# The first normalisation of a two-layer backbone made on the turned tokens: its roots spread by TensorE, its modulation pieces in four places, one polynomial on GpSimd

## The chip, the core and the metric

The kernel runs on one core of one Trainium2 chip. The metric is the device time of one execution in microseconds (us); lower is better. The times given are the median of three runs with the lowest and the highest.

## The reference, cut to what matters

Two layers are computed over 1024 latent tokens and 256 context tokens of width 1024. What the change touches is the start: the modulation of the first layer and its first norm.

```python
def rmsnorm(x, g):
    xf = x.astype(jnp.float32)
    y = xf * lax.rsqrt(jnp.mean(xf * xf, axis=-1, keepdims=True) + EPS)
    return (y * g.astype(jnp.float32)).astype(x.dtype)

def modulate(x, g, shift, scale):
    return rmsnorm(x, g) * (1 + scale) + shift
...
        mod = jnp.split((jax.nn.silu(c) @ ada_w[i] + ada_b[i])[:, None, :], N_MOD, axis=-1)
        h = modulate(x, norm_mix[i], mod[0], mod[1])
...
            lat, cx = even_mixer(h, hc, w_in_ab[j], ...)     # z = h @ w_in
...
    log_a = -LRU_C * jax.nn.softplus(-lam.astype(jnp.float32)) * r
```

Behind it come attention, a short convolution, an output projection, a mixture of 32 experts, and the second layer (pooling, a recurrent scan, experts again). None of that is touched.

## The kernel before, in words

`first_layer` runs `prologue` and then `even_projections`; each is a block with a program for each engine, and at a block's end all engines meet at a barrier. So what the prologue costs is the time at which its last engine reaches that barrier.

The prologue (lines 343 to 542) has these strands, which run beside each other and are ordered by semaphores alone:

- **SP** issues the loads in this order: ten tiles of x and ctx (128 tokens each, 512 KB, line 446), the four pieces of `ada_w` that the first norm needs (2 MB each, line 566), the first three weight tiles `w_ab` (512 KB each, lines 342 and 339), and a store of the first 512 turned tokens (`save_x`, 2 MB, line 681). The four pieces have three places (`ada_open` with 3), so the load of the last one waits until TensorE has used the first.
- **TensorE** (PE) turns each x tile by eight 128x128 transposes into PSUM (`x_turn`, line 465), later turns the normalised rows in the same way (`normed_turn`, line 475), and between those turns multiplies the pieces by silu(c) (`ada_pe`, line 581, behind the tiles 2, 5, 9, and the last piece after it). `ada_turn` (line 598) turns the one resulting row, and `keep_running` (line 247, multiplications whose result is not used) fills the rest.
- **ScalarE** (ACT) sums the squares of each x tile (line 426), makes one square root for all ten tiles (line 429), silu (line 433) and an exponential (line 435), and copies half of the second turns from PSUM (line 439). `ada_row_out` (line 589) copies the modulation row.
- **VectorE** (DVE) copies the turned x from PSUM to `xT` (line 504), makes the reciprocal of the roots (line 515), scales the rows of x in place (line 519), copies the other half of the second turns to `hn` (line 523). Then come 25 chained operations on 128x8 numbers that make `decay`, a softplus by a polynomial (lines 526 to 538), and `ada_finish` (lines 614 to 621), which writes `mods` and `gain`.

`even_projections` reads `hn`, `gain` and `mods`; VectorE and ScalarE split h into two parts there, and the multiplications of line 806 to 808 follow them. For token chunk c (512, 512, 256 tokens) VectorE's low part waits for the store of `xT` (`s_saved[c]`), whose place it takes over. `decay` is first read in the second layer.

Of the kernel before, what the change touches and what calls it, by code (L numbers as in the profile page):

```python
# [14 lines left out]
P = 128  # L15
# [196 lines left out]
class Program:  # L212
# [131 lines left out]
    def prologue(self):  # L344
        nc = self.nc
        with ExitStack() as ctx:
# [13 lines left out]
            s_ss, s_var, s_std, s_rstd = (self.sem(ctx, "s_" + n) for n in ("ss", "var", "std", "rstd"))  # L360
            s_nx, s_np, s_na, s_nd = (self.sem(ctx, "s_" + n) for n in ("nx", "np", "na", "nd"))
            s_dve = self.sem(ctx, "s_dve")
            s_l, s_act = self.sem(ctx, "s_l"), self.sem(ctx, "s_act")
# [3 lines left out]
            ADA_BEHIND = (2, 5, 9)  # L367

            def wait_turn_read(eng, g):

                if g < 2 * NT:
                    eng.wait_ge(s_te, g + 1)
                else:
                    eng.wait_ge(s_nd if g % 2 else s_na, (g - 2 * NT) // 2 + 1)
# [9 lines left out]
            def _(act):  # L384
# [51 lines left out]

                for t in range(NT):
                    act.wait_ge(s_np, 2 * t + 1)
                    act.activation(half_of(hn, 2 * t), turned(2 * NT + 2 * t), ACT.Copy).then_inc(s_na, 1)
                self.ada_row_out(act, ada, 0)  # L440

            @block.sync
            def _(sp):
                for t in range(NT):
                    src = self.i["x"][0, t * P:(t + 1) * P, :] if t < LT else self.i["ctx"][0, (t - LT) * P:(t - LT + 1) * P, :]
                    sp.dma_start(xin[:, t, :], src).then_inc(s_x[t], 16)
                for h in range(NA):
                    self.ada_load(sp, ada, h)
                for m in range(3):
                    self.load_even(sp, m)  # L450
                sp.wait_ge(s_te, 2 * NT)
                self.save_x(sp, 0)

            @block.tensor
            def _(pe):
                pe.wait_ge(s_const, 16)

                def x_turn(n):
# [3 lines left out]
                    if n >= NPT:  # L462
                        wait_turn_read(pe, n - NPT)
# [5 lines left out]
                def normed_turn(n):  # L469
                    t, half = n // 2, n % 2  # L470
                    g = 2 * NT + n
                    pe.wait_ge(s_nx, t + 1)
                    wait_turn_read(pe, g - NPT)
                    for k in range(4):
                        ins = pe.transpose(pt[g % NPT][:, k * P:(k + 1) * P],
                                           xin[:, t, (4 * half + k) * P:(4 * half + k + 1) * P], self.c("ident"))
                    ins.then_inc(s_np, 1)

                for t in range(NT):
                    x_turn(2 * t)  # L480
                    x_turn(2 * t + 1)
                    if t == ROWS_BEHIND:
                        pe.wait_ge(s_rows, N_LOAD[0])
                        for i in range(2):
                            n = min(P, N_ROWS - i * P)
                            pe.transpose(pr[:, i * P:i * P + n], rows[i][0:n, :], self.c("ident", n, n)).then_inc(s_rt, 1)
                pe.wait_ge(s_silu, 2)
                for t in range(NT):
                    normed_turn(2 * t)
                    normed_turn(2 * t + 1)  # L490
                    if t in ADA_BEHIND:
                        self.ada_pe(pe, ada, ADA_BEHIND.index(t))
                self.ada_pe(pe, ada, NA - 1)
                self.ada_turn(pe, ada, 0)
                self.keep_running(pe, pr[:], 4)

            @block.vector
            def _(dve):
                link = Chain(dve, s_dve)
                dve.memset(self.silu[:], 0.0).then_inc(ada["zero"], 1)  # L500
                L = self.cols[:, ROW["lru_lambda"]:ROW["lru_lambda"] + 2 * BR]
                for n in range(2 * NT):
                    dve.wait_ge(s_tp, n + 1)
                    dve.tensor_copy(half_of(self.xT, n), turned(n)).then_inc(s_te, 1)
                    if n == 2 * ROWS_BEHIND + 1:
# [6 lines left out]
                dve.wait_ge(s_ss, NT)  # L512
                dve.tensor_scalar(stat[:, 1, :], stat[:, 0, :], 1.0 / D, EPS, ALU.mult, ALU.add).then_inc(s_var, 1)
                dve.wait_ge(s_std, 1)
                dve.reciprocal(stat[:, 3, :], stat[:, 2, :]).then_inc(s_rstd, 1)
                dve.wait_ge(s_rstd, 1)
                for t in range(NT + 2):
                    if t < NT:
                        dve.tensor_scalar(xin[:, t, :], xin[:, t, :], stat[:, 3, t:t + 1], None, ALU.mult).then_inc(s_nx, 1)
                    if t >= 2:  # L520
                        n = 2 * (t - 2) + 1
                        dve.wait_ge(s_np, n + 1)
# [2437 lines left out]
```

## Time and profile before

| | us |
|---|---|
| median of 3 runs | 2343.88 |
| lowest, highest | 2340.59, 2344.8 |
| span of the profiled execution | 2340.7 |
| prologue: start to the first TensorE work behind its barrier | 49.37 |
| mean granted TensorE clock of the span | 0.964 |

The span runs from the first to the last instruction of the one execution that was profiled; the times of the runs hold what little lies around it too, and none of them is marked as that execution's own. TensorE is busy 92% of the span, VectorE 41%, ScalarE 33%, GpSimd 8%. The prologue is 2% of it: the timeline of each engine from 0 to 50 us is the view to read, since a share over the whole span says nothing on it.

### The profile page before, as it was taken

How to read it: one execution, taken by the hardware profiler on the slowest of the kernel's cores; microseconds unless marked ns; L12 is line 12 of the kernel's file. 1: busy time of each engine (PE TensorE's matmuls, PEld its weight loads, DVE VectorE, ACT ScalarE, POOL GpSimd, SP SyncE). 2: the span in 40 equal slices, each digit the busy share in tenths (PEclk: the TensorE clock that was granted, in tenths of full speed). 3: DMA queues.
4: the chain of work that ended last, by engine and by line, in shares of the span. 5: the costliest groups of instructions: out<-in, count | busy, mean ns of one | idle time of the engine just before them, and what ended most of it. 6: DMA issues, size and time to landing. Idle time of an engine off the chain costs nothing. (4 is left out here: it accounts for less than half of the span.)

```text
span 2340.7 us, 33433 instructions
## 1 busy us (share of the span) xinstructions
PE 2160.9 (92%) x14090; PEld 1203.8 (51%) x14090; DVE 970.1 (41%) x1477; ACT 765.2 (33%) x1154; POOL 178.3 (8%) x126
## 2 busy tenths in 40 slices
PE   7999989989997999999999789898989999998875
PEld 5788876546663555555555344445843333332222
DVE  6333326656235445444454454666462111111113
ACT  5411005544133434444344256564231010100001
POOL 0010000000000000000000303550000000000002
PEclk9999999999998999999999999999999999999987
DMA  9201117026629999999999801001158999999996
GB/s 355 59 28 37 37 46 322 1 82 243 225 79 348 425 419 427 427 426 424 427 427 385 276 10 36 27 10 36 36 192 367 425 419 413 422 426 426 426 427 247
DMA packets 147673, 601.00 MB, mean 257 GB/s; under 512 B 25060, under 2 KB 61632, under 8 KB 122560
## 3 DMA queue, kind: packets, MB, share of 16 engines
q1 hardware_dynamic: 117824, 520.67, 55.4%
q0 software_dynamic: 11952, 43.52, 4.8%
q10 hardware_dynamic: 17744, 34.62, 4.0%
q8 instruction: 115, 1.88, 0.3%
q14 instruction: 38, 0.31, 0.0%
HBM read 537.43 MB, written 61.34 MB: 256 GB/s over the span
## 5 line engine op out<-in xcount | busy, mean ns | idle before, releaser
L2038 PE MATMUL ph<-w,x_t 128*32 128x512 f32 x4352 | 498.2, 611 | 33.3 <-DMA w<-in_exp_w 32.2
L2038 PEld LDWEIGHTS ph<-w,x_t 128*32 128x32 f32 x4352 | 142.1, 112 | 334.7 <-issue 330.5
L2273 DVE TENSOR_TENSOR hidden<-hidden,ph 64x512 f32<-64x512 f32 x68 | 73.8, 1085 | 441.7 <-ACT hidden L2191 440.8
L2075 PE MATMUL py<-w,g_t 128*32 128x512 f32 x2176 | 247.2, 594 | 2.4 <-DVE g_t L2283 1.3
L2191 ACT ACTIVATE hidden<-ph 64x512 f32<-64x512 f32 x68 | 40.2, 591 | 570.1 <-PE ph L2038 570.1
L2264 DVE TENSOR_TENSOR w_low<-w,w_high 128x1024 fp32r<-128x1024 f32 x156 | 180.5, 1219 | 13.0 <-ACT w_high L2177 12.8
L2548 PE MATMUL z<-hT,w_cd 128*128 128x512 f32 (+1 forms) x448 | 183.5, 566 | 0.0
L1624 POOL DMA_INDIRECT x_rows<-h_tokens,index x47 | 44.4, 945 | 1668.2 <-PE px L2022 926.8
L806 PE MATMUL z<-h_high,w_hi 128*128 128x512 f32 (+1 forms) x432 | 159.6, 370 | 3.9 <-DVE h_low L901 3.5
L2177 ACT ACTIVATE w_high<-w 128x1024 fp32r<-128x1024 f32 x156 | 152.1, 1048 | 19.5 <-PE ph L2048 15.5
L807 PE MATMUL z<-h_low,w_hi 128*128 128x512 f32 (+1 forms) x432 | 155.7, 360 | 0.0
L808 PE MATMUL z<-h_high,w_lo 128*128 128x512 f32 (+1 forms) x432 | 155.7, 360 | 0.0
L2075 PEld LDWEIGHTS py<-w,g_t 128*32 128x32 f32 x2176 | 67.2, 110 | 144.2 <-issue 142.6
L2548 PEld LDWEIGHTS z<-hT,w_cd 128*128 128x128 f32 x448 | 85.0, 192 | 90.1 <-issue 88.1
L1439 PE MATMUL z<-Y_high,w_o_hi 128*128 128x512 f32 (+1 forms) x320 | 121.8, 380 | 6.9 <-DVE Y_low L1497 4.2
L1441 PE MATMUL z<-Y_high,w_o_lo 128*128 128x512 f32 (+1 forms) x320 | 118.4, 370 | 0.0
L1440 PE MATMUL z<-Y_low,w_o_hi 128*128 128x512 f32 (+1 forms) x320 | 118.4, 370 | 0.0
L806 PEld LDWEIGHTS z<-h_high,w_hi 128*128 128x128 f32 x432 | 83.2, 193 | 21.4 <-DVE h_low L901 6.2
L807 PEld LDWEIGHTS z<-h_low,w_hi 128*128 128x128 f32 x432 | 83.1, 192 | 12.4 <-issue 1.2
L808 PEld LDWEIGHTS z<-h_high,w_lo 128*128 128x128 f32 x432 | 83.2, 192 | 12.2
L1153 DVE CUSTOM_DVE_ANT_0 scores<-s_pair,band,minus_sink 128x640 f32<-128x640 f32 (+1 forms) x80 | 61.1, 801 | 45.1 <-PE s_pair L1079 45.0
L1439 PEld LDWEIGHTS z<-Y_high,w_o_hi 128*128 128x128 f32 x320 | 60.7, 190 | 30.7 <-issue 9.7
(372 smaller groups left out, 2979.8 us busy)
## 6 DMA issues: line engine op xcount, KB each, us to landing
w<-in_exp_w SPq DMA_DIRECT2D x192, 2048.0 KB, 23.5
ada_raw<-in_ada_w SPq DMA_DIRECT2D x13, 2048.0 KB, 8.9
y_slots<-y_rows ACTq DMA_DIRECT2D x136, 128.0 KB, 9.7
w<-in_ada_w SPq DMA_DIRECT2D x8, 2048.0 KB, 13.6
y_slots<-zero SPq DMA_DIRECT2D x29, 512.0 KB, 15.0
h_tokens<-h_rows ACTq DMA_DIRECT2D x18, 512.0 KB, 4.4
w_ab<-in_w_in_ab SPq DMA_DIRECT2D x14, 512.0 KB
y_slots<-y_rows ACTq DMA_DIRECT2D x26, 256.0 KB
```

Source lines behind the costliest of these rows:

```text
L806: pe.matmul(z[n % 2][:, 0:size], w_hi[:, m % 2, k, :], h_hi, start=(k == 0), stop=False)
L807: pe.matmul(z[n % 2][:, 0:size], w_hi[:, m % 2, k, :], h_lo, start=False, stop=False)
L808: ins = pe.matmul(z[n % 2][:, 0:size], w_lo[:, m % 2, k, :], h_hi, start=False, stop=(k == KT - 1))
L1439: pe.matmul(out, w_hi[:, k, slot(m)], Y_hi[:, k, own[c]], start=(k == 0), stop=False)
L1440: pe.matmul(out, w_hi[:, k, slot(m)], self.Y_lo[:, k, own[c]], start=False, stop=False)
L1441: ins = pe.matmul(out, w_lo[:, k, slot(m)], Y_hi[:, k, own[c]], start=False, stop=(k == 2 * BR - 1))
L2038: ins = pe.matmul(ph[row:row + UNIT, :], xt[:, k, at:at + UNIT], w13[place[u + n] % RING][:, half, k, :], start=(k == 0), stop=(k == KT - 1))
L2075: ins = pe.matmul(py[bufs[i][0]][row:row + UNIT, :], gt[:, k, n * UNIT:(n + 1) * UNIT], w2[place[u + n] % RING][:, k, half * 512:(half + 1 ...
L2177: act.activation(self.w_high[:, c % HI_RING, :].rearrange("p (a n) -> p a n", a=2), src, ACT.Copy).then_inc(s_hi, 1)
L2264: dve.tensor_tensor(low_part, whole, self.w_high[:, c % HI_RING, :].rearrange("p (a n) -> p a n", a=2).bitcast(F32), ALU.subtract).then_in ...
L2273: dve.tensor_tensor(hid[PAIR:P, :].rearrange("s (k q) -> s q k", k=FT), hid[0:PAIR, :].rearrange("s (q k) -> s q k", k=FT), ph[PAIR:P, :]. ...
L2548: ins = pe.matmul(z[n % 2][:, 0:size], w[:, m % NW, k, :], hT[:, k, at:at + size], start=(k == 0), stop=(k == KT - 1))
```

## The change

The norm is no longer made on rows. The squares are summed as before, but the roots are made for each token chunk (tiles 0 to 3, 4 to 7, 8 and 9) as soon as its squares are there; TensorE spreads the reciprocal roots over all partitions by transposes of a broadcast column (`spread`), and VectorE multiplies the turned x by them from PSUM (`normed`), straight into `hn`. The second turn of the rows, with its scaling and its twenty copies, is gone. The four pieces of `ada_w` have four places. A place that is not loaded yet serves as the target of the squares, so its load waits for the last square. SP stores the first turned chunk between the second piece and the third. TensorE multiplies 3, 3, 3, 3 and 1 times in `keep_running` around the pieces. Of the chain for `decay` VectorE keeps two operations; GpSimd does the other 25.

```diff
-            ada = self.ada_open(ctx, "ada0", 3, ADA_FIRST, [(0, len(ADA_FIRST))], [self.ada_first[:, i, :, :] for i in range(2)])
+            bc = [self.ps(ctx, "bc", [P, 512]), pt[0], pt[1]]
+            ada = self.ada_open(ctx, "ada0", NA, ADA_FIRST, [(0, NA)], [self.ada_first[:, i, :, :] for i in range(2)])
+            squares = [ada["raw"][NA - 1][:, 2 * n:2 * n + 2, :].rearrange("p a n -> p (a n)") for n in range(4)]
...
             @block.scalar
+                act.wait_ge(s_const, 16)
+                act.activation(stat[:, 2, 0:1], self.c("ones", 1), ACT.Sqrt)
                 for t in range(NT):
-                    act.wait_ge(s_x[t], 16)
-                    act.activation(hn[:].rearrange("p k t -> p (k t)")[:, t * D:(t + 1) * D], xin[:, t, :], ACT.Square,
-                                   accum_out=stat[:, 0, t:t + 1]).then_inc(s_ss, 1)
-                act.wait_ge(s_var, 1)
-                act.activation(stat[:, 2, :], stat[:, 1, :], ACT.Sqrt).then_inc(s_std, 1)
+                    square(t)
+                    if t == 4:
+                        root(0)
+                    if t == 8:
+                        root(1)
+                root(2)
...
-                for t in range(NT):
-                    act.wait_ge(s_np, 2 * t + 1)
-                    act.activation(half_of(hn, 2 * t), turned(2 * NT + 2 * t), ACT.Copy).then_inc(s_na, 1)
...
             @block.sync
-                for h in range(NA):
-                    self.ada_load(sp, ada, h)
-                for m in range(3):
+                self.ada_load(sp, ada, 0)
+                self.ada_load(sp, ada, 1)
+                sp.wait_ge(s_te, 2 * len(part[0]))
+                self.save_x(sp, 0)
+                self.ada_load(sp, ada, 2)
+                self.load_even(sp, 0)
+                sp.wait_ge(s_ss, NT)
+                self.ada_load(sp, ada, 3)
+                for m in range(1, 3):
                     self.load_even(sp, m)
-                sp.wait_ge(s_te, 2 * NT)
-                self.save_x(sp, 0)
...
             @block.tensor
+                def spread(c):
+                    pe.wait_ge(s_rstd, c + 1)
+                    if c:
+                        pe.wait_ge(s_te, 2 * NT)
+                    for i, t in enumerate(part[c]):
+                        ins = pe.transpose(bc[c][:, i * P:(i + 1) * P], stat[:, 3, t:t + 1].to_broadcast([P, P]), self.c("ident"))
+                    ins.then_inc(s_bc, 1)
...
+                    if t == ROWS_BEHIND + 1:
+                        spread(0)
+                spread(1)
+                spread(2)
+                pe.wait_ge(s_cols, 1)
+                self.keep_running(pe, pr[:], 3)
                 pe.wait_ge(s_silu, 2)
-                for t in range(NT):
-                    normed_turn(2 * t)
-                    normed_turn(2 * t + 1)
-                    if t in ADA_BEHIND:
-                        self.ada_pe(pe, ada, ADA_BEHIND.index(t))
-                self.ada_pe(pe, ada, NA - 1)
+                for h in range(NA):
+                    if h:
+                        self.keep_running(pe, pr[:], 3)
+                    self.ada_pe(pe, ada, h)
                 self.ada_turn(pe, ada, 0)
-                self.keep_running(pe, pr[:], 4)
+                self.keep_running(pe, pr[:], 1)
...
             @block.vector
+                def normed(c, k):
+                    at, size = CHUNKS[c]
+                    dve.wait_ge(s_bc, c + 1)
+                    dve.wait_ge(s_te, 2 * part[c][-1] + 2)
+                    dve.tensor_tensor(hn[:, k, at:at + size], self.xT[:, k, at:at + size], bc[c][:, 0:size], ALU.mult).then_inc(s_hn, 1)
...
+            @block.gpsimd
+            def _(pool):
+                link = Chain(pool, s_pool)
+                pool.wait_ge(s_lr, 1)
+                link.step(pool.tensor_tensor(lam[:, 5, :], lam[:, 2, :], lam[:, 5, :], ALU.mult))
...
                 for s, sign in enumerate((-1.0, 1.0)):
-                    link.step(dve.tensor_scalar(self.decay[:, s, :], lam[:, 0, :], sign * LRU_C, None, ALU.mult))
+                    link.step(pool.tensor_scalar(self.decay[:, s, :], lam[:, 0, :], sign * LRU_C, None, ALU.mult))
```

On SP, the queue of the loads in the prologue and behind its barrier (`ada_first` and `ada_raw` are places of the `ada_w` pieces, `x_t_saved` is the store of turned tokens), as a piece of the difference:

```order
-L446 DMA xin<-in_x 128x1024 x8
-L446 DMA xin<-in_ctx 128x1024 x2
-L566 DMA ada_first<-in_ada_w 128x8x512 x2
-L566 DMA ada_raw<-in_ada_w 128x8x512
-L566 DMA ada_first<-in_ada_w 128x8x512 [waits ada0_used]
-L342 DMA w_ab<-in_w_in_ab 128x8x128 x2
...
+L450 DMA xin<-in_x 128x1024 x8
+L450 DMA xin<-in_ctx 128x1024 x2
+L601 DMA ada_first<-in_ada_w 128x8x512 x2
+L716 DMA x_t_saved<-xT 1024x1x512 [waits s_te]
+L601 DMA ada_raw<-in_ada_w 128x8x512
+L342 DMA w_ab<-in_w_in_ab 128x8x128
```

The store of the first chunk and one weight tile now stand ahead of the last piece's load; the row of that load, with its new wait, comes next:

```order
L601 DMA ada_raw<-in_ada_w 128x8x512 [waits s_ss]
L342 DMA w_ab<-in_w_in_ab 128x8x128
L339 DMA w_ab<-in_w_in_ab 128x8x64 x2
L346 UNCONDITIONAL_BRANCH
L780 UNCONDITIONAL_BRANCH [waits barrier_Pool_Activation_PE_DVE_SP_release]
L716 DMA x_t_saved<-xT 1024x1x512
```

The last piece now waits for the squares where it waited for a place, and two weight tiles follow it ahead of the barrier.

On TensorE, the end of the prologue after the change, from the spreading on (`bc` and `pt` take the spread roots, `pr` the unused products, `ada_rows_ps` the modulation row):

```order
L482 MATMUL pt<-const,x_stats 128x128 x6
L247 MATMUL pr<-const 128x512 x3
L616 MATMUL ada_rows_ps<-ada_first,silu_c 32x512 x8
L247 MATMUL pr<-const 128x512 x3
L616 MATMUL ada_rows_ps<-ada_first,silu_c 32x512 x8
L247 MATMUL pr<-const 128x512 x3
L616 MATMUL ada_rows_ps<-ada_raw,silu_c 32x512 x8
L247 MATMUL pr<-const 128x512 x3
L616 MATMUL ada_rows_ps<-ada_raw,silu_c 32x512 x8
L633 MATMUL ada_ps<-const,ada_row 128x32 x4
L247 MATMUL pr<-const 128x512
```

Before, 80 transposes stood around the four pieces and four unused multiplications at the end; now twelve unused multiplications stand ahead of the pieces and one at the end.

## Rows read from the trace of the kernel before

**Rows 1.** Timeline of PE in the prologue: start, us, line, operation, count [idle before]

```profile
24.25 5.38 PE L475 MATMUL pt<-const,xin 128*128 128x128 f32 x24 [5.27 <-ACT silu_c L433]
...
40.12 1.92 PE L581 MATMUL ada_rows_ps<-ada_raw,silu_c 128*32 128x512 f32 x16
41.86 1.90 PE L581 MATMUL ada_rows_ps<-ada_first,silu_c 128*32 128x512 f32 x16
44.48 1.08 PE L598 MATMUL ada_ps<-const,ada_row 128*128 128x32 f32 x8 [0.72 <-ACT ada_row L589]
45.39 3.68 PE L247 MATMUL pr<-const 128*128 128x512 f32 x8
49.37 2.81 PE L247 MATMUL z<-const 128*128 128x512 f32 x6 [0.30 <-PEq L346]
```

**Rows 2.** Timeline of DVE in the prologue and just behind its barrier

```profile
9.45 6.72 DVE L504 COPY xT<-pt 128x512 f32<-128x512 f32 x11 [0.16 <-PE pt L465]
...
16.99 3.67 DVE L504 COPY xT<-pt 128x512 f32<-128x512 f32 x6
...
40.83 0.16 DVE L526 TENSOR_SCALAR lam<-lam 128x8 f32<-128x8 f32 x1
...
46.08 0.15 DVE L540 TENSOR_SCALAR cols<-cols 128x1 f32<-128x1 f32 x1
46.27 0.19 DVE L614 TENSOR_TENSOR mods<-ada_ps,cols 128x32 f32<-128x32 f32 x1
...
46.70 0.17 DVE L621 TENSOR_TENSOR gain<-gain,cols 128x16 f32<-128x16 f32 x1
```

**Rows 3.** Timeline of ACT in the prologue

```profile
10.54 1.06 ACT L426 ACTIVATE hn<-xin 128x1024 f32<-128x1024 f32 x1
...
11.60 1.04 ACT L426 ACTIVATE hn<-xin 128x1024 f32<-128x1024 f32 x1
...
22.59 1.28 ACT L433 ACT_TABLE_LOAD   x1
23.88 0.32 ACT L433 ACTIVATE silu_c<-cols 128x8 f32<-128x8 f32 x2
...
43.83 0.60 ACT L589 ACTIVATE ada_row<-ada_rows_ps 128x512 f32<-128x512 f32 x1 [3.58 <-PE ada_rows_ps L581]
```

**Rows 4.** Timeline of SP, which issues the loads: start, us of issuing

```profile
14.22 5.25 SPq L566 DMA_DIRECT2D ada_raw<-in_ada_w  x1
31.84 0.37 SPq L566 DMA_DIRECT2D ada_first<-in_ada_w  x1
...
41.67 8.92 SPq L681 DMA_DIRECT2D x_t_saved<-xT  x3
```

**Rows 5.** Tile view of `ada_raw`, the third piece, 0 to 60 us

```profile
DMA to landing us min/median/max: 20.1/20.1/20.1
```

**Rows 6.** Tile view of `ada_first`, the three other pieces, 0 to 100 us

```profile
DMA to landing us min/median/max: 8.0/17.3/22.6
```

**Rows 7.** DMA view of 34 to 50 us: 40 slices of 0.4 us, rate in each

```profile
GB/s 358 404 399 410 410 410 410 410 410 389 384 379 338 328 293 289 289 291 291 292 305 257 246 258 212 220 261 309 397 404 410 410 410 410 410 410 410 410 410 287
```

**Rows 8.** Windows of 2 us: busy us of PE, PEld, DVE, ACT, POOL, then PEclk, DMA share, GB/s

```profile
24.00:26.00 2.00, 1.75 (x8) 1.75 (x9) 0.93 (x2) 1.97 (x5) 0.00 (x0) 0.50 1.05 389
...
30.00:32.00 2.00, 2.00 (x19) 0.54 (x12) 1.02 (x2) 0.00 (x0) 0.00 (x0) 0.95 1.05 401
```

**Rows 9.** Groups of DVE by form: turned x by a spread root, in the second layer

```profile
L2731 DVE TENSOR_TENSOR hT<-xT,pxg 128x512 f32<-128x512 f32 x16 | 9.9, 680 | 3.0 <-PE pxg L2489 3.0
```

**Rows 10.** Timeline of POOL in the second layer: pairs of 128x8 products

```profile
1471.85 0.48 POOL L2865 TENSOR_TENSOR pool<-pool,const 128x8 f32<-128x8 f32 x2
1472.41 2.34 POOL L2866 TENSOR_TENSOR pool<-pool 128x1024 f32<-128x1024 f32 x1
...
1569.46 1.76 POOL L2865 TENSOR_TENSOR pool<-pool,const 128x8 f32<-128x8 f32 x2
```

**Rows 11.** Timeline of DVE at the same two times

```profile
1472.52 3.58 DVE L2790 TENSOR_TENSOR lru<-lru 128x1283 f32<-128x1283 f32 x1 [3.38 <-ACT lru L2622]
...
1568.22 2.35 DVE L2797 TENSOR_TENSOR_SCAN lru<-lru 128x1024 f32<-128x1024 f32 x1
```

More of the change, by code:

```diff
@@ L359, in prologue @@
             s_rt, s_tp, s_te = self.sem(ctx, "s_rt"), self.sem(ctx, "s_tp"), self.sem(ctx, "s_te")
[L360 to L363, printed above, removed]
+            s_ss, s_var, s_std, s_rstd, s_bc, s_hn = (self.sem(ctx, "s_" + n) for n in ("ss", "var", "std", "rstd", "bc", "hn"))
+            s_dve, s_pool = self.sem(ctx, "s_dve"), self.sem(ctx, "s_pool")
+            s_l, s_act, s_lr = self.sem(ctx, "s_l"), self.sem(ctx, "s_act"), self.sem(ctx, "s_lr")
             block = ctx.enter_context(nc.Block())
@@ L366, in prologue @@
             ROWS_BEHIND = 6
[L367 to L374, printed above, removed]
+            part = [range(at // P, (at + size) // P) for at, size in CHUNKS]
+            of_chunk = [slice(r[0], r[-1] + 1) for r in part]
             def half_of(tile, n):
@@ L499, in _, with variance, inverse @@
                 link = Chain(dve, s_dve)
+                def variance(c):
+                    dve.wait_ge(s_ss, part[c][-1] + 1)
+                    dve.tensor_scalar(stat[:, 1, of_chunk[c]], stat[:, 0, of_chunk[c]], 1.0 / D, EPS, ALU.mult, ALU.add).then_inc(s_var, 1)
+                def inverse(c):
+                    dve.wait_ge(s_std, c + 1)
+                    dve.reciprocal(stat[:, 3, of_chunk[c]], stat[:, 2, of_chunk[c]]).then_inc(s_rstd, 1)
+                def normed(c, k):
[3 more added lines that the diff above has]
+                    dve.tensor_tensor(hn[:, k, at:at + size], self.xT[:, k, at:at + size], bc[c][:, 0:size], ALU.mult).then_inc(s_hn, 1)
                 dve.memset(self.silu[:], 0.0).then_inc(ada["zero"], 1)
@@ L511, in _ @@
                         dve.tensor_copy(lam[:, 1, :], lam[:, 3, :]).then_inc(s_l, 1)
[L512 to L522, printed above, removed]
-                        dve.tensor_copy(half_of(hn, n), turned(2 * NT + n)).then_inc(s_nd, 1)
@@ L534, in _ @@
-                link.step(dve.tensor_tensor(lam[:, 7, :], lam[:, 7, :], lam[:, 5, :], ALU.mult))
-                link.step(dve.tensor_scalar(lam[:, 0, :], lam[:, 0, :], 0.0, None, ALU.max))
-                link.step(dve.scalar_tensor_tensor(lam[:, 0, :], lam[:, 7, :], 2.0, lam[:, 0, :], ALU.mult, ALU.add))
+                    if n == 18:
+                        variance(1)
+                inverse(1)
+                for k in range(KT // 2):
+                    normed(0, k)
+                variance(2)
@@ new lines, in _ @@
+                inverse(2)
+                for k in range(KT // 2, KT):
+                    normed(0, k)
+                for c in (1, 2):
+                    for k in range(KT):
+                        normed(c, k)
+                        if c == 1 and k == 3:
+                            dve.wait_ge(s_act, 1)
+                            link.step(dve.tensor_scalar(lam[:, 4, :], lam[:, 2, :], 2.0, None, ALU.add))
+                            dve.reciprocal(lam[:, 5, :], lam[:, 4, :]).then_inc(s_lr, 1)
@@ new lines, in _ @@
+                link.step(dve.tensor_scalar(self.param("q_norm"), self.param("q_norm"), -(HD ** -0.5), None, ALU.mult))
+                dve.wait_ge(s_hn, len(CHUNKS) * KT)
+                self.ada_finish(dve, ada, 0)
+            @block.gpsimd
[3 more added lines that the diff above has]
+                link.step(pool.tensor_tensor(lam[:, 5, :], lam[:, 2, :], lam[:, 5, :], ALU.mult))
+                link.step(pool.tensor_tensor(lam[:, 6, :], lam[:, 5, :], lam[:, 5, :], ALU.mult))
+                link.step(pool.memset(lam[:, 7, :], 1.0 / 17))
+                for n in range(7, -1, -1):
+                    link.step(pool.tensor_tensor(lam[:, 7, :], lam[:, 7, :], lam[:, 6, :], ALU.mult))
+                    link.step(pool.tensor_scalar(lam[:, 7, :], lam[:, 7, :], 1.0 / (2 * n + 1), None, ALU.add))
+                link.step(pool.tensor_tensor(lam[:, 7, :], lam[:, 7, :], lam[:, 5, :], ALU.mult))
+                link.step(pool.tensor_scalar(lam[:, 0, :], lam[:, 0, :], 0.0, None, ALU.max))
+                link.step(pool.tensor_scalar(lam[:, 7, :], lam[:, 7, :], 2.0, None, ALU.mult))
+                link.step(pool.tensor_tensor(lam[:, 0, :], lam[:, 7, :], lam[:, 0, :], ALU.add))
```

33 lines of the change are left out of this document (13 added, 20 removed).

## The prediction

> **What bounds the kernel now.** The change lies in the first 50 us of a span of 2340.7 us, so the shares of the whole span are no help; I read the timelines of the engines in the prologue first, then when its loads land, then the rate of the DMA engines.
>
> The timelines show who comes last to the barrier. On TensorE the last piece of modulation starts at 41.86, its row is turned at 44.48, unused multiplications run from 45.39 to 49.07, and behind the barrier it starts again at 49.37 [rows 1]. VectorE is done at 46.87: it spends 40.83 to 46.23 on the chain for the decay and the gain of q, and 0.6 us more on the modulation [rows 2]. So the barrier waits for TensorE, 2.2 us longer than for VectorE. Ahead of that TensorE goes from second turns to pieces without a long gap, after an idle time of 5.27 us until silu at 24.2 [rows 1, 3].
>
> The loads show what would come next if that were shorter. The third piece is issued at 14.22 and lands 20.1 us later, at 34.3 [rows 4, 5]; the fourth is issued at 31.84, when its place comes free, and lands 8.0 us later, at 39.8 [rows 4, 6]. The issue at 14.22 takes 5.25 us because the queue is full [rows 4]: the DMA engines have never been idle since x. From 34 us they give 380 to 410 GB/s until the fourth piece is in, some 290 and then 250 GB/s for the weight tiles with their short rows, and 410 GB/s for the store [rows 7]. Before the change the fourth piece lands 2.0 us ahead of its use. **The margin of the prologue against its loads is 2 us, not more.**
>
> **The change part by part.**
>
> *The second turn and its copies.* Gone are 80 transposes on TensorE, ten scalings and ten copies on VectorE, ten copies on ScalarE. In their place come ten transposes and 24 products. A product of 512 columns takes 0.68 us [rows 9], with copies of the same size, 0.69 us long, following each other every 0.61 us (11 in 6.72) [rows 2]; I take 0.60 and 0.35 for 256 columns (estimate: half and the same overhead), so 16 x 0.60 + 8 x 0.35 = 12.4 us. When do they start? A square takes 1.04 us [rows 3]; the root's small warming operation ahead puts the fourth square's end at 10.54 + 0.21 + 4 x 1.04 = 14.9, and VectorE, which would be there at 13.8 (its tenth copy), stands 1.2 us, with the copies queued behind it and TensorE's turns behind those. Five small operations of some 0.2 us are also among the copies. The copies, done at 20.66 before [rows 2], end at about 23.0; the products end at 23.0 + 12.4 + 1.1 (the last chunk's root, two operations for the decay) = 36.5. All of this hides as long as the fourth piece comes later than that, which it does: cost and gain nothing.
>
> *The silu.* ScalarE's second root waits for VectorE's 19th copy (22.3), the last square ends at 23.7, the last root at 26.0, and after a table load of 1.28 us and 0.32 us silu is there at 27.6, 3.4 later than now [rows 3]. The pieces on TensorE start later by that, beside loads that come later still.
>
> *The order of the loads.* This is the term of the sum. The third piece would land at 34.3 with nothing put ahead of it. Now the store (128 x 8 x 512 numbers, 2.1 MB) goes first: 5.1 us at 410 GB/s. Then the third piece lands at 39.4. One weight tile (0.52 MB) at 290 GB/s takes 1.8 us, the fourth piece 5.3 us at 395 GB/s: **it lands at 34.3 + 5.1 + 1.8 + 5.3 = 46.5**, against 39.8 now. That it has a place of its own gains it nothing: its old wait for the place cost the load 39.8 - 34.3 - 5.3 = 0.2 us. Its new wait, for the tenth square at 23.7, is over long before the queue gets to it. Bounds: 5.4 us for the store at the 385 GB/s of other slices and 5.5 for the piece give 47.0; if a store went beside the loads and cost them nothing, 41.4. I take 46.5, since in rows 7 a store alone fills the engines.
>
> The Trainium skill, DMA: Bandwidth & Descriptors, section Specifications, gives 358 GB/s as what the HBM leaves to one core. By it the store would take 5.9 us and the prologue would end 0.8 us later than by my sum. Rows 7 show 410 GB/s for the store, so the measurement decides.
>
> *TensorE ahead of the fourth piece.* The spreads end at about 27.0. An unused multiplication takes 0.92 us at the full clock (four in 3.68) [rows 1], a piece 1.74 us (41.86 - 40.12) [rows 1]. In the gap up to 24.25 the granted clock falls to 0.50 of full (1.2 GHz) and is back by 30 to 32 us [rows 8]; TensorE has the same gap here. With three multiplications at half speed, 27.0 + 5.5 + 3 x (1.74 + 2.76) = 46.0, at full speed 43.2. So TensorE would reach the fourth piece at 43.2 to 46.0 if it were there; the load is later by at least 0.5 us.
>
> *From the fourth piece to the barrier.* Its start to the row on ScalarE takes 1.97 us, to the turn 2.62, to the end of the turn 3.53 [rows 1, 3]. Then one unused multiplication, 0.92 us, where four took 3.68, makes 4.45; VectorE needs 0.7 us after the turn, 4.25, as the decay is off its path. With the 0.30 us of the barrier the next block starts 4.75 us after the fourth piece, not 7.51.
>
> *The decay on GpSimd.* 25 chained steps, from about 31.5, when VectorE has done its two. A pair of 128x8 products takes 0.48 us with VectorE idle and 1.76 us with VectorE at work on SBUF [rows 10, 11]. Here VectorE's products read one operand from PSUM and end at 36.5, so I take the near end, 0.28 us a step with the 0.08 us up to the next operation [rows 10], (0.48 + 0.08) / 2: done at 38.5, 12 us ahead of the barrier; cost nothing.
>
> **The sum.** The next block starts at 46.5 + 4.75 = 51.25 us, against 49.37: **1.9 us later** (at 47.0: 2.4; with TensorE as the bound at 46.0: 1.4). Behind the barrier nothing is gained back: the store that is done early was not waited for in the old order, and the second and third stores follow the barrier as before. The profiled span lies 3.2 us below the median of the runs; I add the difference to the median: 2343.9 + 1.9 = **2345.8**. About 0.2% (4.7 us) is what a measurement of this kernel tells from no change, so the forecast is: no difference that can be told.
>
> **The rivals.**
>
> *The store goes beside the loads.* Then the fourth piece lands at 41.4 and TensorE's own order decides, 43.2 to 46.0; the next block starts at 48.0 to 50.8, 1.4 us earlier to 1.4 later: 2342.5 to 2345.3. For it: store and load have different directions, and no stretch here shows both at once in a full queue. Against it: 410 GB/s is reached by either alone.
>
> *GpSimd comes last.* This ends on the slow side. It decides from (50.95 - 31.5) / 25 = 0.78 us a step on. At the far end, (1.76 + 0.08) / 2 = 0.92, the chain ends at 31.5 + 23.0 = 54.5, the block starts at 54.8: 5.4 us later, 2349.3. For it: two of the steps' kinds alternate, and GpSimd is at work for the first time in the execution. Against it: its dear pair stood beside a busy VectorE [rows 11]. The Trainium skill, GPSIMD Engine Reference, section Instruction dispatch, adds about 6 us for the first call of freshly loaded code; by that the chain would end at 44.5, still ahead of the barrier, and no run here shows such a load.
>
> *The early end.* Gone are the 2.2 us by which TensorE keeps the barrier waiting now, and the decay's 5.2 us on VectorE; a reader who follows the engines alone gets 44 us for the prologue, 5 us less: 2338.9. Against it: it needs the fourth piece at 39.5, ahead even of its landing now, and TensorE at its fourth piece at 39.5, where it is not ready before 43.2.
>
> **How the numbers follow.** Loads in order: 70 in 100. Store beside the loads: 14. GpSimd last: 8. The early end, or a gain behind the barrier that I don't see: 5. Something slower that I don't see: 3. The first two lie within 0.2%, less a few in 100 where the runs themselves scatter by 2 us to either side: same 0.81, faster 0.06, slower 0.13. The range takes the second rival's 2342.5 and the sum's 2346.3 with that scatter, and reaches to GpSimd's 2349.3: 2341.0 to 2349.5.
>
> **What would show it.** In the changed profile: the fourth piece's multiplications start at 46 to 47 us after a wait for its load; the third piece's at 41; the store lands between the second and third piece; the products on VectorE end before 40, and VectorE then stands idle; GpSimd's steps take 0.3 us; the next block starts at 51. I would be wrong if the fourth piece lands before 43, if GpSimd's last step is the last thing ahead of the barrier, or if the stretch from the barrier to the first projections gets shorter than it is.

## The result, and the profile after

The changed kernel takes 2352.2 us in the median, against 2344.8 for the kernel before on the same chip: ratio 1.0046, with an interval of 1.0032 to 1.006. Measured again beside the last experiments it is 1.0040 (1.0025 to 1.0056). By these ratios it is slower by 9.4 to 10.8 us; the medians differ by less, 7.4 us and then 9.0. The forecast of no difference is wrong either way. The profiled execution has a span of 2348.6 us, against 2340.7.

The prologue went as forecast. TensorE's timeline there, of the changed kernel (start, us, line, what, how many, and the idle time ahead of it with what ended it):

```profile
29.63 1.92 PE L616 MATMUL ada_rows_ps<-ada_first,silu_c 128*32 128x512 f32 x16
...
39.66 1.92 PE L616 MATMUL ada_rows_ps<-ada_raw,silu_c 128*32 128x512 f32 x16 [0.70 <-DMA ada_raw<-in_ada_w]
41.52 2.84 PE L247 MATMUL pr<-const 128*128 128x512 f32 x6
46.31 1.92 PE L616 MATMUL ada_rows_ps<-ada_raw,silu_c 128*32 128x512 f32 x16 [1.96 <-DMA ada_raw<-in_ada_w]
48.95 1.08 PE L633 MATMUL ada_ps<-const,ada_row 128*128 128x32 f32 x8 [0.72 <-ACT ada_row L624]
49.87 1.10 PE L247 MATMUL pr<-const 128*128 128x512 f32 x2
51.33 2.81 PE L247 MATMUL z<-const 128*128 128x512 f32 x6 [0.35 <-PEq L346]
```

The fourth piece starts at 46.31, after a wait of 1.96 us for its load, and the next block at 51.33, where the old one started at 49.37 [rows 1]. VectorE (timeline) waits 14.92 us for the modulation once its products are done:

```profile
32.78 2.40 DVE L523 TENSOR_TENSOR hn<-xT,pt 128x256 f32<-128x256 f32 x7
35.10 0.14 DVE L557 TENSOR_SCALAR cols<-cols 128x1 f32<-128x1 f32 x1
50.17 0.19 DVE L649 TENSOR_TENSOR mods<-ada_ps,cols 128x32 f32<-128x32 f32 x1 [14.92 <-PE ada_ps L633]
```

Then I took the starts of the same instructions in both timelines, all along the span. The changed execution is 1.9 us late at 60 us, and still 1.4 at 744. By 811 it is 6.1 late. So the place to read is layer 0's feed-forward, some 700 us behind the change, in lines that the change doesn't touch. TensorE there, in the kernel before:

```profile
740.71 3.33 PE L581 MATMUL bc<-w,silu_c 128*32 128x512 f32 x16 [1.79 <-DMA w<-in_ada_w]
744.81 2.22 PE L1717 MATMUL bc<-in_unit,at_place 128*32 128x26 f32 x160 [0.77 <-issue]
746.96 0.32 PE L1719 MATMUL bc<-const,rest_col 128*128 128x128 f32 x1
747.12 0.98 PE L598 MATMUL tr<-const,hT 128*128 128x32 f32 x8
747.93 3.68 PE L247 MATMUL tr<-const 128*128 128x512 f32 x8
```

and in the changed kernel:

```profile
742.03 3.44 PE L616 MATMUL bc<-w,silu_c 128*32 128x512 f32 x16 [1.76 <-DMA w<-in_ada_w]
746.24 2.23 PE L1752 MATMUL bc<-in_unit,at_place 128*32 128x26 f32 x158 [0.77 <-issue]
752.44 0.31 PE L1752 MATMUL bc<-in_unit,at_place 128*32 128x26 f32 x2 [3.98 <-issue]
752.68 0.48 PE L1754 MATMUL bc<-const,rest_col 128*128 128x128 f32 x1
752.95 1.76 PE L633 MATMUL tr<-const,hT 128*128 128x32 f32 x8
```

```profile
748.00:752.00 4.00, 0.47 (x35) 0.32 (x23) 0.00 (x0) 0.00 (x0) 0.00 (x0) 0.99 0.44 184
752.00:756.00 4.00, 3.56 (x13) 2.84 (x14) 1.10 (x5) 0.00 (x0) 1.16 (x1) 0.50 0.00 0
```

### The profile page after: what moved, and what is told of

The parts are those of the page before. It is cut to its first block and busy times, and to the rows that moved or that the text cites. A ratio compares the mean times of both kernels' runs of the same rounds, so it can differ in the third digit from the quotient of the medians.

```text
span 2348.6 us, 33342 instructions
## 1 busy us (share of the span) xinstructions
PE 2159.8 (92%) x14038; PEld 1199.7 (51%) x14038; DVE 965.5 (41%) x1461; ACT 758.0 (32%) x1146; POOL 183.7 (8%) x151
## 3 DMA queue, kind: packets, MB, share of 16 engines
q8 instruction: 114, 1.87, 0.3%
## 5 line engine op out<-in xcount | busy, mean ns | idle before, releaser
L2073 PE MATMUL ph<-w,x_t 128*32 128x512 f32 x4352 | 491.6, 604 | 36.7 <-DMA w<-in_exp_w 35.5
```

What stands on the lines that cost most here:

```text
L2073: ins = pe.matmul(ph[row:row + UNIT, :], xt[:, k, at:at + UNIT], w13[place[u + n] % RING][:, half, k, :], start=(k == 0), stop=(k == KT - 1))
```

## The experiments

**The suspicion.** What can an engine wait for that no semaphore shows? Its own instructions. The page counts DMA packets with the label "instruction"; of the changed kernel:

```profile
q8 instruction: 114, 1.87, 0.3%
q14 instruction: 39, 0.32, 0.0%
```

Here 1.87 MB in 114 packets are 16.4 KB each. TensorE's program has 14,038 matmuls and as many weight loads in the record, some 250 instructions for each packet of q8; in the kernel before, with 52 more of both, it is 115 packets. So I took q8 for the queue of TensorE's instructions, which come in pieces of 16 KB. The 160 products with their weight loads are 320 instructions in 2.2 us, more than a piece, and large loads keep the DMA engines full just then, 423 GB/s from 744 to 749 us. One packet of q8 passes in the window of 749 to 752 us of the changed kernel, when the loads run out and before the last two products start:

```profile
q1 hardware_dynamic: 35, 0.31, 24.7%
q8 instruction: 1, 0.02, 2.3%
```

The packet's own record runs from 750.00 to 751.10, and TensorE goes on at 752.44.

The **supply theory** says: a removed instruction moves the ends of these pieces for all that follows, and the stall comes where TensorE uses up a piece before the next is in. The rivals: the **timing theory** (the 2 us shift of the prologue makes the step meet the loads of the expert weights), and the **scatter theory** (one odd execution).

**First series: move the instructions alone, move the time alone.** A helper issues small products of the same form as the 160:

```
+    def small(self, pe, out, n):
+        for _ in range(n):
+            pe.matmul(out[0:32, 0:26], self.c("ident", 32), self.const[:, 0:26], start=True, stop=True)
```

Each call of it is two passes and two weight loads, 4 instructions. *a_pad30* and *a_pad12*, in the changed kernel (30, or 12):

```
                         self.keep_running(pe, pr[:], 3)
+                    if h == NA - 1:
+                        self.small(pe, pr, 30)
                     self.ada_pe(pe, ada, h)
```

*b_pad34*, in the kernel before:

```
+                pe.wait_ge(s_cols, 1)
+                self.small(pe, pr, 34)
                 pe.wait_ge(s_silu, 2)
```

*b_delay*, in the kernel before, on VectorE:

```
+                for n in range(6):
+                    link.step(dve.tensor_scalar(xin[:, n, :], xin[:, n, :], 1.0, None, ALU.mult))
                 self.ada_finish(dve, ada, 0)
```

Expected of a_pad30:

> The changed kernel with 30 small fp32 products (60 passes, 120 instructions with their weight loads) put on TensorE ahead of the fourth modulation piece, where it waits 1.96 us for the load: TensorE's instruction stream behind the prologue then stands where it stands in the kernel before, and nothing else is changed. Supply theory (the 3.98 us in front of the last 2 of the 160 small products of the feed-forward's index step is TensorE waiting for its own instructions, and where it comes depends on how many instructions stand ahead): the stall is gone, the index step of layer 0 ends 5 to 6 us earlier against the next block's start, and the time is the kernel before's plus 1.9 us, 0.2 to 0.3 per cent below the changed kernel. Timing theory (the prologue's 2 us shift moves the step onto the expert weights' transfers): the stall stays, the time is the changed kernel's. Scatter theory (the 4 us belong to one profiled execution): the stall may or may not show, the time is the changed kernel's.

Expected of a_pad12:

> The changed kernel with 12 such small products (48 instructions) at the same place. Supply theory: 48 is too few; the 160 small products still run over the ends of two pieces of 256 instructions, so the stall of about 4 us stays, now some 48 instructions earlier in the run (about 134 of the 160 products done instead of 158), and the time is the changed kernel's within 0.1 per cent. If padding by itself were what helps (TensorE busier ahead of the fourth piece), this kernel would gain about as much as the one with 30.

Expected of b_pad34:

> The kernel before with 34 small products (136 instructions, one of them or so a wait) ahead of its wait for the silu, where TensorE idles 5.27 us: the prologue's times stay, and TensorE's stream behind it stands, against pieces of 256 instructions, where it stands in the changed kernel. Supply theory: the index step of layer 0 now shows a stall of about 4 us with the last few of its 160 products left, and the time is the kernel before's plus 4.5 to 6 us (ratio 1.002 to 1.0025). Timing and scatter theories: no stall, ratio 1.000.

Expected of b_delay:

> The kernel before with six scalings of dead rows of x (128x1024, about 0.7 us each) on VectorE ahead of the modulation's last step: the next block starts about 2 us later, at some 51.4 us, with TensorE's instructions untouched. The output is unchanged. Timing theory: the stall of about 4 us shows in the index step as in the changed kernel, and the time is the kernel before's plus 7 to 8 us (ratio 1.003). Supply theory: no stall, the time is the kernel before's plus 2 us (ratio 1.0009).

TensorE's timeline of a_pad12, where 48 instructions more should bring the stall 24 products forward:

```profile
744.60 1.91 PE L1758 MATMUL bc<-in_unit,at_place 128*32 128x26 f32 x134 [0.77 <-issue]
750.48 0.63 PE L1758 MATMUL bc<-in_unit,at_place 128*32 128x26 f32 x26 [3.97 <-issue]
```

The same of b_pad34, the *old* kernel with 34 small products:

```profile
747.12 2.20 PE L1723 MATMUL bc<-in_unit,at_place 128*32 128x26 f32 x157 [0.77 <-issue]
753.11 0.31 PE L1723 MATMUL bc<-in_unit,at_place 128*32 128x26 f32 x3 [3.78 <-issue]
```

And of a_pad30:

```profile
750.53 2.21 PE L1758 MATMUL bc<-in_unit,at_place 128*32 128x26 f32 x160 [0.76 <-issue]
```

158 becomes 134, as worked out beforehand; the old kernel gets the new one's stall, and its ratio is 1.0026 (1.0015 to 1.0037), 6.1 us for an expected 4.5 to 6. Its prologue did not stay as it was, though: the second turns behind the small products took 3.16 us where they had taken 5.38, and the next block starts at 47.79, 1.6 us earlier. a_pad30 has all 160 in one row, with no stall. b_delay starts its next block at 50.72 us instead of 49.37 (1.4 us later, not the 2 expected), has no stall, and the ratio 1.001 (0.9997 to 1.0023). By itself it says little, since the delay was gone by the step: its small products start at 743.01, ahead of the old kernel's 744.81. What tells against the timing theory is the start of this step in all the profiles: with the stall it lies at 744.60, 745.16, 746.13, 746.14, 746.24 and 747.12, without it at 736.15, 743.01, 743.51, 744.81, 744.86, 745.82, 748.97 and 750.53. The two lists overlap, so the stall follows the count of instructions and not the clock on the wall. The scatter theory falls too.

The ratios of the two padded versions of the new kernel don't fit so well: a_pad30 1.002 (1.001 to 1.0031) where 1.0008 was expected, a_pad12 1.0018 (1.0004 to 1.0033) where the changed kernel's was. By the time alone a_pad12, with its stall, gained as much as a_pad30, and that is what its expectation gave to the rival, padding by itself. The intervals are wide, and the changed kernel was not timed beside these two. So this series shows what moves the stall, but not by its times what the stall costs. That asked for a second pad.

**Second series: another pad, the order of the loads, GpSimd.** *c_pad20* puts 20 small products (80 instructions) elsewhere, where TensorE waits for roots:

```
+                pe.wait_ge(s_cols, 1)
+                self.small(pe, pr, 20)
                 spread(1)
                 spread(2)
-                pe.wait_ge(s_cols, 1)
```

*c_order* has the same and the old order of the transfers:

```
-                sp.wait_ge(s_te, 2 * len(part[0]))
-                self.save_x(sp, 0)
                 self.ada_load(sp, ada, 2)
-                self.load_even(sp, 0)
                 sp.wait_ge(s_ss, NT)
                 self.ada_load(sp, ada, 3)
-                for m in range(1, 3):
+                for m in range(3):
                     self.load_even(sp, m)
+                sp.wait_ge(s_te, 2 * len(part[0]))
+                self.save_x(sp, 0)
```

*c_keep1* is c_order with `self.keep_running(pe, pr[:], 1)` in place of 3 ahead of the later pieces, and 23 small products. *c_dve* is the changed kernel with GpSimd's block moved, step by step, to VectorE behind the products (a single execution).

Expected of c_pad20:

> The changed kernel with 20 small products (80 instructions), this time where TensorE waits for the roots of the second token chunk (1.90 us idle). Supply theory: 80 is enough to move the end of a piece of 256 instructions past the start of the 160 small products, so no stall shows in the index step of layer 0; the next block starts at 51.3 us as in the changed kernel, and the time is the kernel before's plus 1.9 us, perhaps up to 5 as with 30 products (ratio 1.0008 to 1.002). The rivals that remain (that the padding ahead of the fourth piece helped, or the place of it) expect the stall back and ratio 1.003 or more.

Expected of c_order:

> The changed kernel with the same 20 products and the old order of the transfers: all four modulation pieces right behind x, then the three weight pieces, then the store of x. The prediction's step on the order of the loads says that the fourth piece now lands at about 36 us instead of 46.3; TensorE, kept running by its 3 fillers ahead of each piece, then ends the fourth piece last, at some 45.6 us, and the next block starts at 48.7 us, 2.6 earlier than in the changed kernel and 0.7 earlier than in the kernel before. Time: 2 to 3 us under the kernel with 20 products alone, ratio to before 0.9997, and no stall in the index step. If the order of the loads is not what sets the block's start, the start stays at 51.3.

Expected of c_keep1:

> As the kernel before this one in the list (old order of the transfers), with 1 filler instead of 3 ahead of the second to fourth modulation piece and 23 small products instead of 20, so that TensorE's stream stands where no stall is expected. TensorE then ends the fourth piece at some 40 us, behind its landing at 36, VectorE's products end at 35.2 and GpSimd's chain at 37.6: the next block starts at about 43.2 us, 6.1 earlier than in the kernel before, and if the layers give nothing back the time is the kernel before's less 6 us (ratio 0.9974). If the first weight piece (landing at about 41 us) or a lower TensorE clock holds the block up, the start lies at 44 to 47 and the ratio at 0.998 to 0.999.

Expected of c_dve:

> The changed kernel with GpSimd's polynomial put back on VectorE, behind its products. VectorE's 24 products end at 35.2 us and it then waits until 50.2 for the modulation rows, so the 23 steps of some 0.2 us (4.7 us) are covered: the next block still starts at 51.3 us and the stall of about 4 us still shows in the index step, as TensorE's instructions are those of the changed kernel. The GpSimd part of the change is then worth nothing either way.

c_pad20 shows no stall:

```profile
745.82 2.19 PE L1757 MATMUL bc<-in_unit,at_place 128*32 128x26 f32 x160 [0.77 <-issue]
```

Its ratio is 1.0005 (0.9992 to 1.0019): with 80 instructions that do nothing, it is 8 to 9.6 us below the changed kernel of the other series (1.0040 or 1.0046 less 1.0005). That is more than the stall itself is found to cost below. Its next block starts at 51.24, so the prologue's 1.9 us are still in it.

c_order's fourth piece no longer waits: it starts at 44.69, behind TensorE's own fillers, and the next block at 49.70, not at 48.7. One us is lost where the first fillers ran at half speed (5.33 us for six passes, 3.90 in c_pad20; from 28 to 30 us the granted clock is 0.50, in c_pad20 1.00). The ratio is 0.9997 (0.9984 to 1.0009). Of the 1.9 us that the prologue lost, the order of the loads is 1.5 (51.24 - 49.70).

In c_keep1 the fourth piece lands at 39.7, where I had said 36. TensorE, with less to do, waits 2.18 us for it, and the granted clock goes from 1.00 (38 to 40 us) to 0.50 (42 to 44 us): its timeline shows 2.87 us for 16 products that took 1.92 elsewhere, and the eight turns take 1.92 instead of 1.08:

```profile
36.40 1.13 PE L251 MATMUL pr<-const 128*128 128x512 f32 x2
39.70 2.87 PE L620 MATMUL ada_rows_ps<-ada_raw,silu_c 128*32 128x512 f32 x16 [2.18 <-DMA ada_raw<-in_ada_w]
43.27 1.92 PE L637 MATMUL ada_ps<-const,ada_row 128*128 128x32 f32 x8 [0.70 <-ACT ada_row L628]
45.00 2.05 PE L251 MATMUL pr<-const 128*128 128x512 f32 x2
47.35 4.51 PE L251 MATMUL z<-const 128*128 128x512 f32 x6 [0.30 <-PEq L350]
```

Its next block starts at 47.35, 2.0 us ahead of the old one, where 43.2 was expected, or 44 to 47 with a lower clock; the ratio is 0.9994 (0.9982 to 1.0006), not 0.9974.

c_dve's next block starts at 51.39 and its stall is 3.71 us, again ahead of the last 2 products: in the prologue the move to GpSimd is worth nothing either way.

**Third series: the better version, the same without the pad, and both kernels again.** *d_keep2* is c_order with 2 fillers ahead of the later pieces and 24 small products; *d_nopad* is d_keep2 without the 24. *d_after* and *d_before* are the two kernels unaltered.

Expected of d_keep2:

> The changed kernel with the old order of the transfers, 2 fillers ahead of the second to fourth modulation piece (the run with 1 let TensorE's clock fall: its fourth piece took 2.87 us and what followed ran at half speed), and 24 small products that put TensorE's stream where no stall comes. The fourth piece lands at 39.7 us as there and is ended at 41.6; the next block starts at about 44.8 us, 4.6 earlier than in the kernel before, with no stall in the index step. If nothing behind gives it back, the time is the kernel before's less 4.6 us (ratio 0.998); if the clock's later drops take it back as they did behind 500 us in the run with 1 filler, 0.999 to 1.000.

Expected of d_nopad:

> The kernel before this one in the list without the 24 small products. Supply theory: counted from where the stalls came so far, the end of a piece of 256 instructions now lies 8 or so instructions behind the run of 160 small products, in the eight turns of the modulation row that follow it, and TensorE crosses two such ends within 2.5 us: a stall of 3 to 4 us shows there, not in the run itself, and the time is 4 to 5 us above the same kernel with the products (ratio of the two 1.0017 to 1.002). If the stall belonged to the small products themselves, it would show within them.

Expected of d_after:

> The changed kernel once more, unaltered, beside the others on one chip. By the runs so far its parts are 1.9 us of the prologue and about 4.5 us net of the stall: the kernel before's time plus 6.4 us (ratio 1.0027). The first measurement of it said 1.0046 (1.0032 to 1.006); if that holds, 4 us more are lost in places where TensorE's clock falls.

Expected of d_before:

> The kernel before, once more, for a second profile of it: whether the two waits of 2.83 and 1.31 us at 1317 and 1324 us, which none of the other profiles shows, belong to it or to that one execution. Supply theory as it stands says nothing of them (they follow a loop, not a count of instructions); expected: absent, all else as before within 0.3 us up to 1300 us.

**d_keep2 beats both kernels:** ratio 0.997 (0.9955 to 0.9986), a median of 2336.0 against 2341.8. In its timeline TensorE runs without a gap into the fourth piece, which has landed by then:

```profile
37.40 1.92 PE L620 MATMUL ada_rows_ps<-ada_raw,silu_c 128*32 128x512 f32 x16
39.26 1.99 PE L251 MATMUL pr<-const 128*128 128x512 f32 x4
41.17 1.92 PE L620 MATMUL ada_rows_ps<-ada_raw,silu_c 128*32 128x512 f32 x16
43.81 1.08 PE L637 MATMUL ada_ps<-const,ada_row 128*128 128x32 f32 x8 [0.72 <-ACT ada_row L628]
...
46.18 1.83 PE L251 MATMUL z<-const 128*128 128x512 f32 x2 [0.35 <-PEq L350]
```

The next block starts at 46.18, 3.2 us ahead of the old one and not the 4.6 expected. The ratio is worth 7.0 us, which is more: its one profile is 4.0 us ahead of the old kernel's at 500 us and 8.7 at the small products, and why it gains between the two is not settled.

d_nopad shows the stall where the count put it, behind three of the eight turns that follow the small products:

```profile
745.16 2.30 PE L1751 MATMUL bc<-in_unit,at_place 128*32 128x26 f32 x160 [0.76 <-issue]
747.39 0.32 PE L1753 MATMUL bc<-const,rest_col 128*128 128x128 f32 x1
747.55 0.42 PE L632 MATMUL tr<-const,hT 128*128 128x32 f32 x3
750.71 1.27 PE L632 MATMUL tr<-const,hT 128*128 128x32 f32 x5 [2.74 <-issue]
...
1759.31 1.57 PE L1751 MATMUL bc<-in_unit,at_place 128*32 128x21 f32 x127 [3.19 <-DVE in_unit L1924]
1764.94 0.24 PE L1751 MATMUL bc<-in_unit,at_place 128*32 128x21 f32 x1 [4.06 <-issue]
```

So it doesn't belong to the small products: turns wait too, if a piece ends among them. The wait is shorter here, 2.74 us against an expected 3 to 4. My expectation said nothing of layer 1, where the same step now has a stall of its own, 4.06 us ahead of the last of its 128 products. The ratio is 1.0022 (1.0005 to 1.0039), that is 0.5% or some 12 us above d_keep2, where 4 to 5 were expected. The two stalls don't make up all of it: in the two profiles d_nopad is already 9.0 us behind d_keep2 when the small products of layer 0 start (745.16 and 736.15), ahead of both stalls and with the two level at 500 us. So the price of a stall can't be read from this pair of times.

d_after repeats its stall (3.96 us, behind 158 products) and its ratio, 1.0040, above the 1.0027 that its expectation made of the parts. d_before has no stall. The two waits of 2.83 and 1.31 us that its expectation gave to one execution are in every profile, 1.9 to 3.5 us at the first place and 0.85 to 1.31 at the second, put down to VectorE's `y_b` instead of "issue". What the first profile of that kernel alone has is 3.24 us of waiting for `lru_total` at 1337.8 (0.51 in all the others) and 1.76 us for `y_b` at 1328.5 (0.57 in the others). So that profile was some 4 us unlucky, and the 7.9 us between the first two spans understate the change. d_before was expected within 0.3 us of it up to 1300 us; there it is 1.8 us ahead.

**All 13 profiles besides the first one of before, by one measure**, the time from the first of layer 0's small products to the first multiplication of the experts (`px`, 753.24 - 744.81 = 8.43 us in the kernel before). Without a stall (d_before, b_delay, c_pad20, c_order, a_pad30, c_keep1, d_keep2): 8.6 to 9.7 us. With one (d_nopad, c_dve, b_pad34, a_pad12, after, d_after): 13.6 to 14.8. There is nothing between. c_keep1 has 0.20 us of waiting behind 124 products and counts as without. Against the first profile of before, the six with a stall lose 3.6 to 5.2 us from the start of the small products to 811 us, the seven without between -2.3 and 1.0.

**Why one kernel stalls and the next does not.** Each of the 160 is two instructions, a pass and its weight load, so the place of the stall in one kernel gives the end of a piece in every other (an estimate with 256 instructions, that is 128 products, to a piece). It falls behind product 158 in the changed kernel, 134 in a_pad12, 157 in b_pad34 and 164 in d_nopad, which counts on into the turns; the end before it then lies 6 to 36 products into the same burst, and all of these stall. It falls behind 124 in c_keep1, 118 in c_pad20 and c_order, 116 in d_keep2, 98 in a_pad30 and some 97 in the old kernel; there the end before it lies ahead of the burst, and none waits longer than c_keep1's 0.20 us. So in these kernels one end in the burst is not enough: it takes two.

**The packet and the end of the stall.** Seven stalls and c_keep1's 0.20 us each end 1.2 to 1.5 us after a packet of q8 has passed (1762.46 to 1763.45 in layer 1 of d_nopad, for a restart at 1764.94). No other idle time of TensorE in the 14 traces that is over 1 us long is put down to "issue", but for the two of the first profile of before that are named above. What no run shows is the part of the large loads: they run beside every one of these bursts, and no run takes them away.

## Why the prediction was wrong

*The order of the loads:* right. Fourth piece in at 46.5 by the sum, used at 46.31; third piece 39.4 and 39.66 (not the 41 among the signs). c_order shows that it is this order that sets the block's start.

*From the fourth piece to the barrier, and the block's start:* right, 4.75 us by the sum, 5.02 measured (51.33 - 46.31); 51.25 and 51.33. That the start is met within 0.1 us has some luck in it: the first part is 0.2 us too long and the second 0.3 too short.

*Second turn, silu, decay:* right inside the prologue. Products end by 36.5 in the sum, 35.2 measured; silu 27.6 and 26.5; GpSimd's chain done 38.5 and 37.6, ahead of the barrier by 13 us. c_dve shows that the block's start is the same with it on either engine.

*TensorE ahead of the fourth piece:* right. It would have been ready at 44.36 (41.52 + 2.84), inside 43.2 to 46.0.

*The step that failed* is in the part on the second turn and its copies: 80 transposes gone, "cost and gain nothing", and with it the sum's "Behind the barrier nothing is gained back". Both ask what the removed instructions cost where they stood. Their number sets how TensorE's stream falls into pieces for the rest of the program, and the new fall puts two ends of pieces into one burst, the second of them two products before its end. The price is 4.0 us of standing and then a low clock: 6.3 us from the small products to `px` (14.74 against 8.43), of which the experts' first steps give some back (1.4 us late before, 6.1 after: 4.7 us in all).

1.9 and 4.7 make 6.6 us; 9.4 to 10.8 were measured by the ratios, 7.4 and 9.0 by the medians. The rest is not settled. The profiles offer this: six that reach 1590 us later than the first profile of before did by over 1 us (after, d_after, a_pad30, b_pad34, c_order, c_dve) lose another 3 to 8 us by 1785; five that are there earlier (d_before, b_delay, c_pad20, c_keep1, a_pad12) lose none. Windows there, of b_pad34 and then of d_before, show the granted clock falling in the one and not in the other (the three last columns are clock, DMA share, GB/s):

```profile
1630.00:1640.00 10.00, 9.26 (x48) 8.07 (x47) 8.67 (x14) 5.07 (x9) 0.00 (x0) 0.85 0.00 0
1720.00:1730.00 10.00, 8.76 (x22) 4.11 (x24) 4.26 (x6) 3.29 (x5) 0.00 (x0) 0.71 0.33 65
```

```profile
1630.00:1640.00 10.00, 9.99 (x44) 7.93 (x44) 9.27 (x15) 4.36 (x7) 0.00 (x0) 1.00 0.00 0
1720.00:1730.00 10.00, 8.70 (x70) 4.28 (x70) 6.79 (x19) 5.11 (x9) 0.00 (x0) 1.00 0.78 295
```

That is one execution of each kernel, and no run moved this alone: d_nopad and d_keep2 don't fit it cleanly. It may also be why a_pad30, 3.3 us late at 1590 and 10.7 at 1785 without a stall, measured above its expected ratio.

*The rivals:* the store did not go beside the loads, GpSimd was not last, and the early end did not come. "Something slower that I don't see" had 3 in 100. That was too little for a program of 14,000 multiplications of which I had read 50 us.

The Trainium skill, Runtime: NRT & Kernel Launch, section Instruction fetch mechanics, bears on the failed step. It says that instructions come in blocks of 16 KiB (256 instructions), and that crossing a boundary is mostly hidden. The packets of q8 agree with the block (16.4 KB each, some 250 instructions). The second half doesn't hold in this step, where the second of two crossings in one burst costs 2.74 to 4.06 us.

## What to carry to other kernels

Where TensorE runs through hundreds of tiny multiplications (here always beside large loads), count the instructions ahead of that burst: adding or removing some anywhere earlier can switch a stall of several us on or off there. A time that moves in a place the change doesn't touch, with "issue" in front of a split group of equal instructions, is the sign; a few dozen small products in an idle gap are the test, and here also the remedy, though one that the next edit can undo. And before a saved wait is counted, see in the DMA timeline which transfer its engine waits for next: here the store and the weight tile put ahead of the last piece's load cost the prologue 1.5 us.

## What the runs showed of the hardware

- From where a piece's end lies in the stream, the one before it is passed when 30 of the 158 products are done in the changed kernel, at about 746.7 us (746.24 + 30 x 14 ns); the next piece's first instruction runs at 752.44, some 5.8 us later. In a_pad12 it is 744.60 + 6 x 14 ns to 750.48, 5.8 us too; in the other four profiles with a stall in layer 0 it is 5.0 to 5.7. The estimate takes 128 products, 256 instructions, to a piece, as the page of the Trainium skill named above has it; the packets of q8 give about 250.
- The stop has a second price: after 3.98 us of standing TensorE runs at 0.50 of its clock (1.2 GHz); the eight turns take 1.76 us for 0.98, and the fillers behind them 5.79 for 3.68.
- A wait of 2.18 us for a load in the prologue was followed by half speed in c_keep1 (granted clock 0.50, 16 products in 2.87 us); 1.96 us in the changed kernel was not (clock 1.00, 16 products in 1.92 us).
